# Where the 32 small products of the late modulation rows stand in TensorE's program

**Trace summary.** One profiled execution on the slowest core, in us unless ns is written; L12 is line 12 of the kernel. 1 busy time (PEld: TensorE's weight loads), 2 busy tenths in 40 slices (PEclk: granted clock), 3 DMA queues, 4 the chain that ended last, 5 costly groups with the idle time before them and its releaser, 6 DMA issues. The chain is left out here.

```text
span 2879.3 us, 43662 instructions
## 1 busy us (share of the span) xinstructions
PE 2555.8 (89%) x17998; PEld 2021.4 (70%) x17998; DVE 1881.2 (65%) x1848; ACT 1411.2 (49%) x1366; POOL 1277.4 (44%) x523
## 2 busy tenths in 40 slices
PE   5876989899798999997998917999999999999998
PEld 3644867688576776675776716888888888888886
DVE  6566566465133333334445385899999999999997
ACT  5465156354222222222433324666666666666664
POOL 1232200212213332231541035877777777777775
PEclk8987989999899999998998958999999999999999
DMA  6243000123322222222551246999999999999995
GB/s 248 81 135 138 1 1 2 53 75 105 114 75 75 79 104 74 71 79 86 226 183 70 92 190 241 371 374 375 372 371 375 377 368 373 375 372 373 377 374 186
DMA packets 102925, 576.51 MB, mean 200 GB/s; under 512 B 9973, under 2 KB 45941, under 8 KB 74618
## 3 DMA queue, kind: packets, MB, share of 16 engines
q1 hardware_dynamic: 94714, 535.60, 49.0%
q0 software_dynamic: 4608, 16.78, 2.4%
q10 hardware_dynamic: 3456, 22.02, 2.0%
HBM read 530.85 MB, written 43.52 MB: 199 GB/s over the span
## 5 line engine op out<-in xcount | busy, mean ns | idle before, releaser
L2533 DVE TENSOR_TENSOR moe_w_low<-moe_w,moe_w_high_sb 128x3072 fp32r<-128x3072 f32 x189 | 910.7, 4831 | 93.0 <-ACT moe_w_high_sb L2486 93.0
L2378 POOL TENSOR_TENSOR moe_w_low<-moe_w,moe_w_high_sb 128x1024 fp32r<-128x1024 f32 (+1 forms) x192 | 768.1, 4059 | 402.2 <-ACT moe_w_high_sb L2486 400.8
L2486 ACT CAST moe_w_high_sb<-moe_w 128x4096 fp32r<-128x4096 f32 x192 | 699.2, 3641 | 157.8 <-PE ps L2407 144.7
L2407 PE MATMUL ps<-moe_w_high_sb,moe_xT_high 128*128 128x512 f32 x1024 | 404.9, 395 | 24.0 <-POOL moe_w_low L2378 19.7
L2407 PE MATMUL ps<-moe_w_high_sb,moe_xT_low 128*128 128x512 f32 x1024 | 399.9, 391 | 0.0
L2407 PE MATMUL ps<-moe_w_low,moe_xT_high 128*128 128x512 f32 x1024 | 399.8, 390 | 0.0
L2407 PEld LDWEIGHTS ps<-moe_w_high_sb,moe_xT_high 128*128 128x128 f32 x1024 | 192.8, 188 | 72.9 <-POOL moe_w_low L2378 31.2
L2407 PEld LDWEIGHTS ps<-moe_w_high_sb,moe_xT_low 128*128 128x128 f32 x1024 | 192.8, 188 | 40.9
L2407 PEld LDWEIGHTS ps<-moe_w_low,moe_xT_high 128*128 128x128 f32 x1024 | 193.0, 188 | 38.9
L2407 PE MATMUL ps<-moe_w_high_sb,moe_hiddenT_high 128*128 128x512 f32 x512 | 203.7, 398 | 0.0
L2407 PE MATMUL ps<-moe_w_high_sb,moe_hiddenT_low 128*128 128x512 f32 x512 | 199.7, 390 | 0.0
(11 more groups left out here) (395 smaller groups left out, 5239.7 us busy)
## 6 DMA issues: line engine op xcount, KB each, us to landing
moe_w<-w_experts SPq DMA_DIRECT2D x192, 2048.0 KB, 9.7
late_w_sb<-w_ada SPq DMA_DIRECT2D x32, 512.0 KB, 4.8
gdns_tiles<-gdn_tiles ACTq DMA_DIRECT2D x16, 1024.0 KB, 5.9
gate_logits<-gain_and_affinities SPq DMA_DIRECT2D x48, 256.0 KB, 2.2
mix_w_branch<-w_mix SPq DMA_DIRECT2D x16, 768.0 KB, 6.5
mix_sigmoids<-gate_logits SPq DMA_DIRECT2D x16, 768.0 KB, 4.3
w_ada_sb<-w_ada SPq DMA_DIRECT2D x8, 1024.0 KB, 12.5
gdn_w_in<-w_cols SPq DMA_DIRECT2D x16, 512.0 KB, 4.2
```

What stands on the lines that cost most here:

```text
L2378: g.tensor_tensor(wl[j % RING][:, a:], w[j % RING][:, a:], wh[:, j % SPLIT, a:].bitcast(F32), ALU.subtract).then_inc(s_lop, 1)
L2407: mm = nc.tensor.matmul(out, lhs(a, k), rhs(b, k), start=(first and n == 0 and m == 0), stop=(last and n == len(ks) - 1 and m == 2))
L2486: nc.scalar.copy(wh[:, j % SPLIT, :], w[j % RING][:]).then_inc(s_hi, 1)
L2533: v.tensor_tensor(wl[j % RING][:, 0:DVE_COLS], w[j % RING][:, 0:DVE_COLS], wh[:, j % SPLIT, 0:DVE_COLS].bitcast(F32), ALU.subtract).then_i ...
```

**Starting point.**

| | before |
|---|---|
| time, median of 3 runs | 2880.01 us |
| profiled execution: time / span | 2881.5 us / 2879.3 us |
| mean granted clock of TensorE | 0.945 |
| PE busy, whole span | 2555.8 us (89%) |
| DVE / ACT / POOL busy | 1881.2 / 1411.2 / 1277.4 us |
| PE busy from 160 to 190 us, granted clock | 21.13 us of 30, 0.77 |
| first / last start of a late piece's product | 107.2 / 260.2 us |

**Task.**

```python
mods = silu(c) @ w_ada + b_ada                   # 6 rows of 1024; rows 2 to 5 are the "late" ones
xr, y = h @ w_in[:, XR], h @ w_in[:, Y]          # two projections to 512 channels
u = centred_depthwise_conv(xr, conv_w) + conv_b
for d in range(2):                               # forwards and backwards
    r, i = sigmoid(u @ gate_w[d, 0] + b), sigmoid(u @ gate_w[d, 1] + b)
    log_a = -8 * r * softplus(-lam[d])
    a, b = exp(log_a), sqrt(-expm1(2 * log_a)) * (i * u)
    h = h + linear_scan(a, b)
out = h * gelu(y)
```

**Patch.** The number of pieces per job changes from 2, 2, 3 (x, g, y) to 4, 1, 4. In a projection all but the last of its pieces are now multiplied inside it, behind the second, fourth and sixth weight block; the last one stands behind the projection. SyncE issues the loads that follow the pieces inside ahead of the load of the chunk's weights.

```diff
-        LATE = dict(x=2, g=2, y=3)
+        LATE = dict(x=4, g=1, y=4)
         NLATE = 4 * KD
...
+        def late_inside(i):
+            return [] if JOBS[i][0] == "g" else list(late_after(i))[:-1]
+
+        def late_behind(i):
+            return list(late_after(i))[len(late_inside(i)):]
...
             for i, (kind, c) in enumerate(JOBS):
+                for m in late_inside(i):
+                    if m + 2 < NLATE:
+                        load_late(m + 2)
                 if kind != "g" and chunk(kind, c) + 2 < 2 * C5:
                     load(chunk(kind, c) + 2)
-                for m in late_after(i):
+                for m in late_behind(i):
                     if m + 2 < NLATE:
                         load_late(m + 2)
...
-            def project(kind, c):
+            def project(kind, c, between):
...
+                    if k % 2 and k // 2 < len(between):
+                        late(between[k // 2])
                 mm.then_inc(s_mx if kind == "x" else s_my, 1)
...
                 elif i > 1:
-                    project(kind, c)
-                for m in late_after(i):
+                    project(kind, c, late_inside(i))
+                for m in late_behind(i):
                     late(m)
```

**Outcome.** New time over old: 0.9965, so close to no change.

The changed kernel takes 2867.67 us (median of 15 runs, 2863.33 to 2877.43); beside it the kernel before took 2878.54 us (15 runs, 2874.01 to 2882.12). The medians differ by 10.9 us. The ratio, taken over all these runs, is 0.9965, with a 95% interval from 0.9958 to 0.9973: 0.35% faster, or 10.1 us (7.8 to 12.1). The profiled execution took 2869.79 us, with a span of 2867.7 us and a mean granted clock of 0.946.

The account below looks back on a forecast made before the run. No engine is busy throughout; engines hand work on in turn, so TensorE's delays reach the stage's end. 16.2 us saved behind y, 2.2 lost and 1.8 regained were summed to about 15.5; 15 taken: 2865.0 us, between 2861.0 and 2870.5.

Parts of the forecast that it names:

- The cause: Behind each y projection the third piece waits 3.93 us for its transfer; piece waits cost TensorE 17.0 us in all.
- x 2 and x 3: In these two projections extra pieces cost 2.2 us; the waits and second piece behind gate pair 2 give back 1.8.
- Behind the y projections: Behind each of y 0, 1 and 2, 5.4 us less, net of a 1.6 us longer projection; together 16.2 us.
- by the clock: The gate pair's first half, without long idle time ahead, takes about 2.4 instead of 4.0 us: 1.6 us less.
- The price of a piece inside a projection: Each piece was counted at about 0.52 us, so a y projection becomes 1.6 us longer.
- The end of the stage: y 3 stays hidden behind VectorE's last scans, which end at 262.28 us.
- The wait for the low part of y 1: This fixed 5.7 us wait only shifts.
- The way to slower: Each of 15 pieces inside breaks the projection matmuls, reload waiting too: 1.3 us each, 19.5 more, 2885 us; slower chance 0.04.

**Why the prediction was right, and where a term missed.**

x 2, x 3 and y 0 to y 3 are the projections of these chunks, and a stretch is the time between two of them in TensorE's program; the recurrent stage, in which all of this lies, took 11.3 us less in the profiled execution.

**The cause held.** The forecast was 2865.0 us, 15 us less, because a third piece in a row has to wait for its reload with two buffers, and because the gate pair behind that wait runs at a low clock. The changed kernel takes 2867.67 us, 10.9 less by the medians. The main cause of this is the reload wait: TensorE waited 17.0 us for pieces before and not at all after. With a third buffer and every piece left where it stood, the kernel took 22.4 us less (ratio 0.9922), and with the new counts but all pieces behind their jobs it took 22.3 us more. So the time hangs far more on whether a piece has to wait for its data than on how much piece work stands in front of a gate pair.

The terms of the forecast add up to 15.8 us, not to the 15.5 that it says, and 15 was taken. The stage gave 11.3: 4.5 less than the terms, of which 1.6 us lie in the y projections, 2.4 in x 2 and x 3, and 0.5 behind the y projections. Nearly all of it goes one way, so nothing but the rounding helped. The time looks closer (2.7 us off) than the saving (4.1 us off), because the kernel before took 2878.54 us in the runs beside it and not the 2880.01 us from which the forecast counted; that is luck.

**Behind the y projections: right, and nearly in size.** Without the longer projection, the forecast had 5.4 us less wait and piece work behind each of y 0, 1 and 2 and 1.6 us by the clock, 7.0 us per stretch. The three stretches became 7.4, 7.1 and 6.1 us shorter. The third gave less because its piece had waited only 3.35 us, where the forecast took y 0's 3.93 for all three. From the gate pair's start until ScalarE went on with its table load it took 2.5 us each time, where it had been 4.5, 4.1 and 4.2: 2.0, 1.6 and 1.7 us by the clock (the forecast had 4.0 and 2.4 for it). The clock's part was also seen alone: with the wait kept and filled by 14 products whose results nothing reads, the pair behind y 0 ran at a granted clock of 1.00 instead of 0.68, and the three stretches, up to the first sigmoid, became 2.2, 1.6 and 1.7 us shorter.

In the kernel before, behind 3.93 us of idle time and one piece, the granted clock was 0.50 from 164 to 168 us and 0.98 from 168 to 172. That a TensorE left idle falls to the lower of its two levels is also what the Trainium skill says ("TensorE: Matmul & The Clock Gate", "What's actually happening"). The trace agrees: 0.68 is the mean of a pair that starts low and ends at full clock.

**The price of a piece inside a projection: too low.** It was put at 0.52 us, the piece's own time. It is 0.74 to 0.77 us, as 0.1 us passes ahead of it and 0.1 behind it before the products run 0.23 us apart again. So y 0, 1 and 2 became 2.3, 1.8 and 2.3 us longer instead of 1.6 each, 1.6 us in all above the forecast; y 1 only 1.8, because its start at the low clock was 0.5 us shorter. With the three pieces in one break y 0 took 12.83 us instead of 13.52.

The Trainium skill says that a change of the tiling mode drains TensorE ("TensorEngine Tiling (Array Packing)", "Key Properties"). A piece's one-row products do use another tile shape than the projection's, and the 0.2 us per break fit it; no run changed the tile shape alone, so this cause is open.

**x 2 and x 3: the step that missed most.** The extra pieces there were to cost 2.2 us and the freed waits and the second piece behind gate pair 2 to give 1.8 back. They cost 4.9 (1.83 up to the first sigmoid and 3.04 in x 3) and gave 2.1 back, 2.4 us worse. About 1.5 us of that is mainly the price of a piece inside again (0.72 us each in x 3). The other 0.9 us is a longer start of x 3 at half clock: its first 18 products started within 5.76 us instead of 4.88. The kernel with the new counts alone, whose x 3 starts behind the same 5.20 us of idle time, needed 4.87 us for them, so this part need not belong to the change.

**The end of the stage: right.** The pieces in and behind y 3 cost nothing (25.48 and 25.47 us), since VectorE's last scans and the gated product end later. The wait for the low part of y 1 only moved, as said, from 5.72 to 6.48 us, and y 1 started at 182.91 us in both traces.

**The way to slower did not come.** It needed 1.3 us per piece inside on top of the forecast, with a reload that waits there too. A piece inside cost 0.77 us in all, 0.25 above what was counted, and none waited.

What stays open: with the old counts placed inside, the stage was 4.9 us shorter than with the new ones, and yet the medians are equal (2867.15 and 2867.67 us). That profiled execution took 3 us more in the later DeltaNet scans, where the first and last tile loads are issued 476.2 us apart instead of 473.2, and another 4.1 us from there to its end. In the other five profiles the scans' loads lay 470.9 to 476.7 us apart, although the kernels are equal there. So a stretch of 3 us may be the execution's; that the placement causes it is not shown.

**What to carry to other kernels.**

Small jobs that stream their own data through two buffers may stand two at a time; a third in a row waited here 3.4 to 4.2 us for its transfer, and behind that TensorE started slowly again. Look first for another buffer: here 4 KB per partition of a tensor that is unused in this stage brought about twice the gain of the new order. If work has to be put into another stream, count the breaks beside the pieces: three pieces in one break cost 1.60 us, in three breaks 2.3.

**What the runs showed of the hardware.**

An idle time's length did not tell by itself what clock the next products get. In the kernel before, x 3 starts after 2.89 us of idle time and gets 0.54. The first block shows x 3's first product with its idle time; the rows of stretches show the window, its length, busy time and count of PE, PEld, DVE, ACT and POOL, then TensorE's granted clock, the DMA share and GB/s:

```profile
123.57 0.39 PE L279 MATMUL ps<-hT_ctx_high,lru_w_high_sb 128*128 128x256 f32 x1 [2.89 <-ACT lru_R L558]
```

```profile
123.50:127.00 3.50, 3.43 (x11) 2.88 (x12) 3.43 (x3) 3.46 (x3) 2.28 (x2) 0.54 0.36 120
```

In the kernel that fills the wait behind y 0, 1 and 2 with 14 products, whose program is the same up to there, x 3 starts after 3.34 us of idle time and gets 1.00:

```profile
124.53 0.35 PE L279 MATMUL ps<-hT_ctx_high,lru_w_high_sb 128*128 128x256 f32 x1 [3.34 <-ACT lru_R L568]
```

```profile
124.50:128.00 3.50, 3.47 (x18) 3.04 (x19) 3.43 (x3) 3.46 (x3) 2.32 (x2) 1.00 0.17 57
```

That x 3 took 14.18 us, against 15.74 before. In the changed kernel, after 5.20 us of idle time, the low clock lasted longest:

```profile
127.60:133.00 5.40, 5.36 (x16) 4.52 (x17) 5.33 (x3) 5.33 (x5) 4.20 (x2) 0.50 0.01 3
```

The kernel with the new counts and all pieces behind their jobs has the same 5.20 us of idle time there, and a higher granted clock in a window as long:

```profile
132.30:137.70 5.40, 5.35 (x21) 4.56 (x22) 5.33 (x3) 5.33 (x5) 4.20 (x2) 0.68 0.01 3
```

So a job with equal code ahead of it differs here by 1.6 us from one execution to the next. Two kernels with stages of 161.9 and 162.0 us had medians of 2863.19 and 2867.15 us (4 runs each): small differences of total time say little in this kernel, and the stage in the trace says more.
